# Recurrence of a hybrid encoder layer: convolutions issued in halves among the gate products, another order at its start, gelu ahead of the last keys' copy

**Profile.** One profiled execution on the slowest core, in us unless ns is written; L12 is line 12 of the kernel. 1 busy time (PEld: TensorE's weight loads), 2 busy tenths in 40 slices (PEclk: granted clock), 3 DMA queues, 4 the chain that ended last, 5 costly groups with the idle time before them and its releaser, 6 DMA issues.

```text
span 1438.6 us, 35726 instructions; the slowest of 8 cores (1431.0 to 1438.6 us)
## 1 busy us (share of the span) xinstructions
PE 1234.6 (86%) x13643; PEld 520.0 (36%) x13688; DVE 681.6 (47%) x930; ACT 907.7 (63%) x1122; POOL 465.9 (32%) x461
## 2 busy tenths in 40 slices
PE   2899998747176778999998899999889999999995
PEld 1355553212022222444443343443334434444442
DVE  1578773798863323334125352331635422464226
ACT  4444566887999898756667765666787667330014
POOL 1456441111002202543123653222364321246314
PEclk9899999878689899999999999999999999999998
DMA  8523459999900060322221143423124242345431
GB/s 230 97 38 62 79 75 117 103 116 103 103 1 1 1 205 5 107 106 90 101 108 60 63 152 112 156 90 105 44 90 133 94 159 78 137 137 193 147 146 59
DMA packets 45235, 144.03 MB, mean 100 GB/s; under 512 B 13456, under 2 KB 22800, under 8 KB 34192
## 3 DMA queue, kind: packets, MB, share of 16 engines
q1 hardware_dynamic: 32480, 110.29, 22.6%
q0 software_dynamic: 12592, 31.46, 18.2%
HBM read 164.81 MB, written 29.36 MB: 135 GB/s over the span
## 4 chain that ended last, share of the span: by engine, by line
PE 67%; ACT 14%; issue 8%; DVE 8%; DMA 1%; POOL 1%; DVEq 0%; ACTq 0%; POOLq 0%
PE ps L665 66%; ACT PT L988 7%; ACT L995 2%; ACT lr L988 2%; DMA xT<-xT 1%; ACT la L988 1%; DVE y L1278 1%; DVE dn L1511 1%; DVE gz L1278 1%; DVE HF L1463 1%; DVE gz L1284 1%; POOL ylq L472 1%; DVE H L1284 1%; ACT winq L988 0%; ACT GX L988 0%
## 5 line engine op out<-in xcount | busy, mean ns | idle before, releaser
L988 ACT ACTIVATE PT<-ps,misc 128x1024 bf16<-128x1024 f32 x512 | 537.2, 1122 | 193.4 <-PE ps L665 193.4
L665 PE MATMUL ps<-hb,ring 128*32 128x512 bf16 (+1 forms) x3646 | 229.8, 384 | 7.6 <-DVE gz L1278 4.3
L665 PE MATMUL ps<-AT,ring 128*32 128x512 bf16 (+1 forms) x3033 | 232.6, 379 | 0.5 <-issue 0.2
L665 PE MATMUL ps<-QT,KT 64*128 64x512 bf16 x1024 | 173.1, 392 | 65.1 <-ACT PT L988 59.5
L665 PE MATMUL ps<-PT,VX 128*32 128x512 bf16 x3072 | 218.7, 391 | 0.9 <-DVE dn L1278 0.9
L472 POOL TENSOR_TENSOR AT<-rl 128x512 bf16<-128x512 f32 x128 | 137.5, 1077 | 166.0 <-DVE rl L1281 165.5
L1281 DVE TENSOR_SCALAR rl<-ps 128x512 f32<-128x512 f32 x128 | 88.2, 691 | 184.3 <-PE ps L665 179.4
L1278 DVE TENSOR_TENSOR gz<-ps,rr 128x512 f32<-128x512 f32 x64 | 44.2, 690 | 257.8 <-PE ps L665 255.2
L665 PEld LDWEIGHTS ps<-AT,ring 128*32 128x32 bf16 (+1 forms) x3040 | 106.3, 97 | 114.6 <-issue 1.1
L665 PEld LDWEIGHTS ps<-hb,ring 128*32 128x32 bf16 (+1 forms) x3648 | 103.9, 98 | 116.8 <-issue 18.6
L665 PEld LDWEIGHTS ps<-QT,KT 64*128 64x128 bf16 x1024 | 38.8, 94 | 200.1 <-issue 199.5
(11 more groups left out here) (135 smaller groups left out, 1500.8 us busy)
## 6 DMA issues: line engine op xcount, KB each, us to landing
ring<-wbf SPq DMA_DIRECT2D x80, 1024.0 KB, 5.3
wbf<-wst POOLq DMA_DIRECT2D x20, 1024.0 KB, 99.0
H<-xT SPq DMA_DIRECT2D x4, 2048.0 KB, 12.2
xT<-xT POOLq DMA_DIRECT2D x7, 1024.0 KB, 8.7
out<-H SPq DMA_DIRECT2D x24, 256.0 KB, 7.7
wsq<-w_in SPq DMA_DIRECT2D x8, 384.0 KB, 6.0
wsf<-w_in SPq DMA_DIRECT2D x8, 256.0 KB, 8.8
wsg<-w_in SPq DMA_DIRECT2D x8, 256.0 KB, 10.3
```

What stands on the lines that cost most here:

```text
L665: return e.matmul(out, lhsT=lhsT, rhs=rhs, start=start, stop=stop)
L988: return e.activation(out=out, in_=in_, func=func, **kw)
```

**Starting point.**

- median of 3 runs: 1438.89 us
- lowest: 1436.92 us
- profiled execution, its own time: 1440.15 us
- its span (first to last instruction), slowest core (4): 1438.6 us
- spans of the 8 cores: 1431.0 to 1438.6 us
- mean granted TensorE clock, core 4: 0.949
- busy on core 4: PE, ACT, DVE, POOL: 1234.6, 907.7, 681.6, 465.9 us

**Task.**

```python
hn = rms_norm(h, mix_norm)
q, k, v, xr, xg = split(hn @ w_in)
q, k = axial_rope(rms_norm(q)), axial_rope(rms_norm(k))
y_attn = block_attention(q, k, v)
xc = depthwise_conv(xr, conv_w, width 4, pads (2, 1)) + conv_b
hr = bidirectional_rglru(xc, ...)
y_lru = hr * gelu(xg)
h = h + concat(rms_norm(y_attn), rms_norm(y_lru)) @ w_out
# then: squared-ReLU MLP, gated per-layer input, final norm

# bidirectional_rglru, for each of two directions:
r, i = sigmoid(xc_blocks @ wa + ba), sigmoid(xc_blocks @ wx + bx)
log_a = 8 * r * log_sigmoid(lam)
a = exp(log_a)
u = sqrt(-expm1(2 * log_a)) * (i * xc)
h = scan(a, u)          # h[t] = a[t] * h[t-1] + u[t]; hr is the sum of both
```

**Patch.**

1. A convolution is two steps, `("conv", n, 0)` and `("conv", n, 1)`, of ten matmuls each. From group 2 on, a group with a convolution is issued as gate a, first half, gate b, second half. Both halves write one pair of banks, taken by the first (`HOLDERS`, `HOLDER`, `pair_of`); the ring of four pairs goes by the holders.
2. The first groups: conv 0, conv 1, gates 0a, 0b, 1a, 1b, then conv 2, conv 3. VectorE copies convolutions 2 and 3 after `gmul(1)`, and ScalarE takes the tanh of groups 0 and 1 before `decay(0)`.
3. `gelu()` stands between part2(30) and part2(31), and the tanh of groups 0 and 1 is taken with the gelu table set; the tanh and exp set is loaded ahead of `decay(0)`.

```diff
-STEPS = [("conv", 0), ("conv", 1)]
-for g_ in range(24):
-    STEPS += [("gate", g_, 0), ("gate", g_, 1)]
-    c_ = {0: 4 * (g_ // 6) + 3 if g_ >= 6 else 2, 1: 3 if g_ < 6 else None, 2: 4 * (g_ // 6) + 4, 3: 4 * (g_ // 6) + 5,
-          5: 4 * (g_ // 6) + 6}.get(g_ % 6)
-    if c_ is not None and c_ < 16:
-        STEPS.append(("conv", c_))
+CONV_WITH = {g_: {2: 4 * (g_ // 6) + 4, 3: 4 * (g_ // 6) + 5, 5: 4 * (g_ // 6) + 6, 0: 4 * (g_ // 6) + 3}[g_ % 6]
+             for g_ in range(2, 20) if g_ % 6 in (2, 3, 5, 0)}
+CONVS_AFTER = {1: [2, 3], **{g_: [c_] for g_, c_ in CONV_WITH.items()}}
+
+STEPS = [("conv", 0, 0), ("conv", 0, 1), ("conv", 1, 0), ("conv", 1, 1), ("gate", 0, 0), ("gate", 0, 1), ("gate", 1, 0), ("gate", 1, 1),
+         ("conv", 2, 0), ("conv", 2, 1), ("conv", 3, 0), ("conv", 3, 1)]
+for g_ in range(2, 24):
+    if g_ in CONV_WITH:
+        STEPS += [("gate", g_, 0), ("conv", CONV_WITH[g_], 0), ("gate", g_, 1), ("conv", CONV_WITH[g_], 1)]
+    else:
+        STEPS += [("gate", g_, 0), ("gate", g_, 1)]
 STEP = {s_: k_ for k_, s_ in enumerate(STEPS)}
-PAIR_OF = [(4, 0, 2, 6)[k_ % 4] for k_ in range(len(STEPS))]
+HOLDERS = [s_ for s_ in STEPS if s_[0] == "gate" or s_[2] == 0]
+HOLDER = {s_: k_ for k_, s_ in enumerate(HOLDERS)}
...
-            for k, s in enumerate(STEPS):
+            for s in STEPS:
+                k = HOLDER.get(s)
...
-                if k >= 4:
-
-                    b = STEPS[k - 4]
+                elif k is not None:
+
+                    b = HOLDERS[k - 4]
...
             part2(30)
+            gelu()
             part2(31)
...
-                table("tanh")
+                table("gelu" if g < 2 else "tanh")
                 act((LA, LI)[ty][k].full(), PB(("gate", g, ty)), AF.Tanh, scale=0.5,
...
-            gelu()
-
             e.wait_ge(s_msc, 1)
             for g in range(24):
-                gate(g, 0)
-                gate(g, 1)
+                if g != 1:
+                    gate(g, 0)
+                    gate(g, 1)
+                if g == 0:
+                    gate(1, 0)
+                    gate(1, 1)
...
-                after_gate = STEP["gate", g, 1] + 1
-                if after_gate < len(STEPS) and STEPS[after_gate][0] == "conv":
-                    conv(STEPS[after_gate][1])
+                for n in CONVS_AFTER.get(g, []):
+                    conv(n)
```

More of the change, by code:

```diff
@@ L81 @@
 ROOTS = 4
-STEPS = [("conv", 0), ("conv", 1)]
-for g_ in range(24):
-    STEPS += [("gate", g_, 0), ("gate", g_, 1)]
-    c_ = {0: 4 * (g_ // 6) + 3 if g_ >= 6 else 2, 1: 3 if g_ < 6 else None, 2: 4 * (g_ // 6) + 4, 3: 4 * (g_ // 6) + 5,
-          5: 4 * (g_ // 6) + 6}.get(g_ % 6)
-    if c_ is not None and c_ < 16:
-        STEPS.append(("conv", c_))
+CONV_WITH = {g_: {2: 4 * (g_ // 6) + 4, 3: 4 * (g_ // 6) + 5, 5: 4 * (g_ // 6) + 6, 0: 4 * (g_ // 6) + 3}[g_ % 6]
[8 more added lines that the diff above has]
+        STEPS += [("gate", g_, 0), ("gate", g_, 1)]
 STEP = {s_: k_ for k_, s_ in enumerate(STEPS)}
-PAIR_OF = [(4, 0, 2, 6)[k_ % 4] for k_ in range(len(STEPS))]
+HOLDERS = [s_ for s_ in STEPS if s_[0] == "gate" or s_[2] == 0]
+HOLDER = {s_: k_ for k_, s_ in enumerate(HOLDERS)}
+assert sorted(s_[1] for s_ in HOLDERS if s_[0] == "conv") == list(range(16))
 def late_units(tb):
@@ L340, in PSB, with pair_of @@
         return bass.AP(psb.tensor, psb.offset + p0 * st + bank * 1024 + off, [[st, np_]] + [list(d) for d in dims])
+    def pair_of(s):
+        return (4, 0, 2, 6)[HOLDER[s if s[0] == "gate" else s[:2] + (0,)] % 4]
     def PB(s):
-        return PS(PAIR_OF[STEP[s]], 0, [[1, 1024]])
+        return PS(pair_of(s), 0, [[1, 1024]])
     def FB(u):
@@ L560, in _ @@
             for k, s in enumerate(STEPS):
-                if s[0] == "conv":
+                if s[0] == "conv" and s[2] == 1:
                     n = s[1]
@@ L907, in _, with conv @@
                     "down": down, "pgate": pgate, "proj": proj}
-            def conv(n):
+            def conv(n, half):
                 cc, p = n // 4, 3 - n % 4
@@ L913, in conv @@
                 e.wait_ge(s_dgl, cc + 1)
[L914 to L918, removed]
+                for k in range(10):
+                    o = p * 1024 + half * 512 + k // 2
+                    i_ = mm(PS(pair_of(("conv", n, half)) + half, 0, [[1, 512]]), dg.c((cc * 10 + k) * 128, (cc * 10 + k + 1) * 128),
+                            XR[cc].c(o, o + 512), k == 0, k == 9)
                 i_.then_inc(s_rp, 1)
@@ L925, in gate @@
                 for half in range(2):
-                    i_ = mm(PS(PAIR_OF[STEP["gate", g, ty]] + half, 0, [[1, 512]]), wbd.c(k, k + 128),
+                    i_ = mm(PS(pair_of(("gate", g, ty)) + half, 0, [[1, 512]]), wbd.c(k, k + 128),
                             xcb[CONV_OF[g] % 4].c(half * 512, half * 512 + 512), True, True)
                 i_.then_inc(s_rp, 1)
-            for k, s in enumerate(STEPS):
+            for s in STEPS:
+                k = HOLDER.get(s)
                 if k == 0:
@@ L956, in _ @@
                 if s[0] == "conv":
-                    conv(s[1])
+                    conv(s[1], s[2])
                 else:
@@ L1421, in conv @@
                 cc = n // 4
-                e.wait_ge(s_rp, STEP["conv", n] + 1)
+                e.wait_ge(s_rp, STEP["conv", n, 1] + 1)
                 if n >= 4:
@@ L1426, in conv @@
                     e.wait_ge(q.sem, q.n)
-                ts(xc[n % 4].full(), PB(("conv", n)), prm.c(P_CONVB + cc, P_CONVB + cc + 1), ALU.add).then_inc(s_rd, 1)
+                ts(xc[n % 4].full(), PB(("conv", n, 1)), prm.c(P_CONVB + cc, P_CONVB + cc + 1), ALU.add).then_inc(s_rd, 1)
             gm = {}
@@ L1466, in scan @@
                     if p == 0:
-                        e.wait_ge(s_rp, STEP["conv", cc * 4 + 3] + 1)
+                        e.wait_ge(s_rp, STEP["conv", cc * 4 + 3, 1] + 1)
                     lo, hi = p * 1024, p * 1024 + 1024
```

**After the run.** The kernel needs nearly the same time, 0.41% less.

The changed kernel takes 1432.15 us (median of 5 runs, 1431.43 to 1433.38) against 1438.89; the ratio is 0.9959 with a 95% interval of 0.9948 to 0.9970. The forecast was 1432.0. No program of this document differs from the kernel before by 2%, so the differences are small ones, told by intervals and rows. The profiled execution took 1431.43 us, its spans are 1424.5 to 1429.9 us over the cores (before 1431.0 to 1438.6), on the mean of the eight 1427.7 against 1434.3.

The account below looks back on a forecast made before the run. ScalarE's chain, with its waits for TensorE, was taken to bound the recurrence. Lead 7.0 + 0.1 - 2.7 + 2.0 + 0.5 = 6.9 us, from the median 1438.89 to 1432.0 us; range 1428 to 1436, chance 0.68.

Parts of the forecast that it names:

- The bound: Recurrence ends on ScalarE, which waited 8.8 us for the last key's transpose and 21.4 us in eight pieces for TensorE.
- Part 1: Start: gelu and its table load take 8.6 us of ScalarE's 8.8 idle; first tanh 9.8 us earlier on ScalarE alone.
- Part 2: First groups: TensorE stands 1.4 us for a cast; 7.0 of the 9.8 us lead remain at the first root batch.
- Part 3, first batch: First to second root batch: second half gate later, but VectorE's scan holds group 8; gain 0.1 us.
- Second batch: Second to third root batch: 11a waits for convolution 9's copy, then half a slow convolution precedes 11b; loss 2.7 us.
- Third batch: Third to fourth root batch: half of convolution 12 is done ahead during the roots; gain 2.0 us.
- Fourth batch: Fourth to fifth root batch: scan still holds group 20, VectorE some 0.5 us less late at the roots; gain 0.5 us.
- The lead comes through whole: Attention and all behind it, bound by ScalarE and TensorE, keep the whole lead from the end of the recurrence.
- A: Rival: the halves cover ScalarE's remaining waits on TensorE; 11.5 us more, 1420.5 us; chance 0.12.
- B: Rival, slower: all batches with convolutions pay the second's 2.7 us, 10.8 against 7.0; 1442.7 us; chance 0.08.
- C: Rival: the start gives nothing or its lead does not come through; batches alone -0.1, 1439.0 us; chance 0.08.
- 3 us each way: The walk's own error; the clock state in each of four TensorE restarts is worth up to 2.2 us.

Follow-up runs that it names:

- runs 1 and 3: Against the kernel before: 1 only puts gelu ahead, ratio 0.9958; 3 adds the new order of the first groups, convolutions whole, ratio 0.9955.
- run 10: Changed kernel with the order of the first groups as before, gelu ahead and halves kept; ratio 0.9978 to the kernel before.
- run 6: Changed kernel with matmuls repeated in front of TensorE's stops, so that it restarts at the full clock; ratio 0.9947 to the kernel before.
- runs 6, 7 and 9: Changed kernel with, in turn: TensorE's stops filled, 0.9947; convolutions 10 and 11 whole, 0.9950; copies of convolutions 9 and 10 earlier, 0.9953 (ratios to before).
- runs 11 and 12: Second runs of two edits to the kernel before: gelu ahead only, ratio 0.9968; halves only, ratio 1.004.
- run 5: Kernel before with gelu ahead, halves only in groups 14 and 15, and VectorE's copy of convolution 9 right behind scan 4; ratio 0.9907.

**Why the prediction was right, and where not.**

**The bound.** That ScalarE's chain sets the recurrence held; its waits for TensorE moved rather than went, as the batch walk said.

**Part 1** held: load and gelu fit the idle 8.8 us, and the transpose came 0.2 us behind them. The trace of after agrees with the row and not with the 2.66 us of the Trainium skill (ScalarE: Activation LUTs, What ACT_TABLE_LOAD costs): from the start of the load to gelu 1.30 us again (212.01 to 213.31).

**Part 2** held: 25.3 us to R0; the stop of 1.34 us cost what was forecast (1.49 by runs 1 and 3, 1.65 by run 10) and not the clock. The new order of the first groups is the part of the change that costs time and buys none.

**Part 3, first batch:** +0.1 forecast, 0.3 measured, between -0.1 and 1.0 by core. I held the scan behind convolution 7's copy for the bound; with the stops filled (run 6) the batch is 25.7, so up to 1.2 us was the restart's clock.

**Second batch:** -2.7 against -2.9. The place was right, as runs 6, 7 and 9 show, and on core 4 so are the steps: ScalarE reaches 11b, 12a and 12b at 14.0, 16.6 and 19.2 us behind the decay at 283.00, forecast 14.3, 16.9 and 19.6. But the mechanism was only half there. I followed one chain, TensorE's: product 11a late, then half a convolution at the lower clock. A second chain ends within half a us of it, and I did not walk it: convolution 10's copy, behind scan 7 and the product of group 11 in VectorE's list, holds 12b. It is the last to end on four of the eight cores (0, 2, 5 and 6). So run 6, which takes the lower clock away, gains 0.2 us and not the 2 that the walk has for ten slow matmuls: at the full clock the batch would have been forecast near 29 us, and it is 30.85.

**Third batch:** 2.0 forecast, 2.8 measured, a term that was too small. The 0.32 us in the roots went as forecast. I had priced the half convolution behind the roots at ten slow matmuls, 4.3 us; it took 4.0 on core 4 and 3.2 on core 0. On four cores the batch is 25.6, and on four 25.1, as long as with the stops filled in run 6.

**Fourth batch:** 0.5 forecast, **-0.3** measured; this step failed in its sign. I took VectorE's lateness at the roots to shrink by itself. It grew, as ScalarE's wait for VectorE's product in the roots of R3 shows (core 4 before; then core 4 and core 0 after):

```profile
346.18 1.06 ACT L988 ACTIVATE lr<-la 128x1024 f32<-128x1024 f32 x1 [0.96 <-DVE li L1278]
```

```profile
336.17 1.06 ACT L998 ACTIVATE lr<-la 128x1024 f32<-128x1024 f32 x1 [1.05 <-DVE li L1291]
...
339.66 1.06 ACT L998 ACTIVATE lr<-la 128x1024 f32<-128x1024 f32 x1 [1.61 <-DVE li L1291]
```

The wait of 1.6 us stands on the cores with a fourth batch of 27.4, and the 0.64 us more of it is nearly all that these lose. The third and fourth batch together are 52.4 to 52.5 us on every core, however they divide (25.06 + 27.45, 25.61 + 26.75): what the third batch gains on some cores, VectorE's list takes back in the fourth. Together they were forecast to gain 2.5 and gained 2.4.

**The lead comes through whole: failed.** I let it come through because what follows has no clock of its own. But its speed goes with the granted clock of TensorE: 1.5 us of the 6.7 went in the first 217 us behind R5, as shown with runs 11 and 12. The mean of the spans hides that, as the projection was 1.3 us shorter in that execution. So the 1432.0 is partly luck: the terms of the stretch agree to 0.2 in their sum, with errors of 0.8 and -0.8 in the third and fourth batch, and what is outside of the stretch moved by as much as the single terms.

**The rivals.** A (all waits covered) did not come; in run 5 ScalarE's wait in the second batch is for VectorE's scan, as the window had said. B (slower) needed the second batch's loss in all; only the second pays it. Of C, that the start gives nothing did not come; that it does not come through did in small, from another cause. My 3 us each way for the clock at restarts were too wide: filling the stops gains 0.9 us in all.

**What to carry to other kernels.**

Write down for each buffer of a ring who frees it, and where that release stands in the freeing engine's own list. Splitting a long item between two short ones helps where its buffer is free during a stall (convolution 12) and hurts where it puts a late release ahead of one more short item (convolution 10). The cheapest repair is often in the list of the engine that releases: one copy moved ahead of four VectorE operations was worth 2.0 us.

**What the runs showed of the hardware.**

Filling TensorE's stops with repeated matmuls kept it at the full clock and made all eight cores run the recurrence alike to 0.2 us (S 155.1 to 155.3, against 155.5 to 156.5), for 0.9 us of gain. In the attention, with TensorE busy about 21 to 22 of 30 us in both, the granted clock was 1.00 in one program and 0.89 in another with the same instructions at the same times. Over 1870 matmuls, cores of one execution of the kernel before took 214.5 us at a clock of 0.94 and 218.3 at 0.91; what sets the difference stays open.
